# Reordering ScalarE, VectorE, GpSimd and load-queue work inside the feed-forward stages of a one-core decoder step

**Profile.** One profiled execution on the slowest core, in us unless ns is written; L12 is line 12 of the kernel. 1 busy time (PEld: TensorE's weight loads), 2 busy tenths in 40 slices (PEclk: granted clock), 3 DMA queues, 4 the chain that ended last, 5 costly groups with the idle time before them and its releaser, 6 DMA issues.

```text
span 2488.6 us, 52856 instructions
## 1 busy us (share of the span) xinstructions
PE 2385.0 (96%) x21174; PEld 2114.1 (85%) x21174; DVE 1599.3 (64%) x2642; ACT 1020.5 (41%) x1786; POOL 580.7 (23%) x509
## 2 busy tenths in 40 slices
PE   7999999999989999999999999999799999999996
PEld 7999999988877799666657888877799999998885
DVE  6777766665774747677633444453787876666576
ACT  5333333354534747433333333331533333345443
POOL 4444312110052212000000122333543431110005
PEclk9999999999999999999999999999899999999998
DMA  4565523396535444422113022243355552339652
GB/s 157 177 203 176 188 82 116 130 322 203 179 129 152 129 118 125 123 65 62 33 54 116 28 67 70 71 162 133 130 191 200 181 173 86 126 127 317 201 186 85
DMA packets 306656, 346.58 MB, mean 139 GB/s; under 512 B 39633, under 2 KB 206370, under 8 KB 304882
## 3 DMA queue, kind: packets, MB, share of 16 engines
q1 hardware_dynamic: 252946, 286.85, 35.8%
q10 hardware_dynamic: 52256, 53.62, 6.2%
q0 software_dynamic: 1216, 2.80, 0.4%
HBM read 244.25 MB, written 98.41 MB: 138 GB/s over the span
## 4 chain that ended last, share of the span: by engine, by line
PE 86%; DVE 6%; ACT 3%; issue 3%; DMA 1%; POOL 1%; ACTq 0%; POOLq 0%; DVEq 0%; SPq 0%
PE ps_b L626 18%; PE ps_a L626 18%; PE ps_b L639 8%; PE ps_a L639 8%; PE ps_rk L3003 6%; PE ps_pj L1475 4%; PE ps_wo L3798 4%; PE ps_mp L2191 3%; PE ps_mp L2217 2%; PE ps_pj L1457 2%; PE ps_mp L2205 1%; PE ps_rk L3093 1%; PE ps_mp L2176 1%; PE ps_rk L2999 1%; PE ps_rk L3145 1%
## 5 line engine op out<-in xcount | busy, mean ns | idle before, releaser
L626 PE MATMUL ps_b<-X_b,W_b 128*128 128x272 f32 x3696 | 467.3, 289 | 6.3 <-DVE X_b L913 5.8
L626 PEld LDWEIGHTS ps_b<-X_b,W_b 128*128 128x128 f32 x3696 | 466.2, 190 | 7.4 <-DVE X_b L913 6.0
L626 PE MATMUL ps_a<-X_a,W_a 128*128 128x272 f32 x3696 | 465.2, 288 | 3.2 <-DVE X_a L913 1.8
L626 PEld LDWEIGHTS ps_a<-X_a,W_a 128*128 128x128 f32 x3696 | 463.5, 189 | 4.9 <-DVE X_a L913 2.0
L639 PE MATMUL ps_b<-W_b,H_b 128*128 128x512 f32 x924 | 216.9, 392 | 5.7 <-DVE H_b L984 5.7
L639 PE MATMUL ps_a<-W_a,H_a 128*128 128x512 f32 x924 | 216.2, 391 | 5.7 <-DVE H_a L984 5.7
L639 PEld LDWEIGHTS ps_b<-W_b,H_b 128*128 128x128 f32 x924 | 174.7, 189 | 42.7 <-DVE W_b L952 6.1
L639 PEld LDWEIGHTS ps_a<-W_a,H_a 128*128 128x128 f32 x924 | 174.3, 189 | 42.4 <-DVE W_a L952 6.1
L952 DVE TENSOR_TENSOR W_b<-wraw_b,W_b 128x512 fp32r<-128x512 f32 x154 | 124.8, 816 | 69.9 <-ACT W_b L724 69.5
L952 DVE TENSOR_TENSOR W_a<-wraw_a,W_a 128x512 fp32r<-128x512 f32 x154 | 123.0, 804 | 70.4 <-ACT W_a L724 70.1
L724 ACT ACTIVATE W_a<-wraw_a 128x512 fp32r<-128x512 f32 x154 | 95.9, 629 | 165.6 <-PE ps_a L626 64.4
(11 more groups left out here) (495 smaller groups left out, 4451.7 us busy)
## 6 DMA issues: line engine op xcount, KB each, us to landing
hraw_a<-hidden SPq DMA_DIRECT2D x77, 256.0 KB, 3.6
hraw_b<-hidden SPq DMA_DIRECT2D x77, 256.0 KB, 3.8
wraw_pj<-in_w_in SPq DMA_DIRECT2D x28, 512.0 KB, 4.0
wraw_a<-in_ffa_w_gate SPq DMA_DIRECT2D x22, 512.0 KB, 4.8
wraw_a<-in_ffa_w_up SPq DMA_DIRECT2D x22, 512.0 KB, 4.9
hraw_a<-in_ffa_w_down SPq DMA_DIRECT2D x22, 512.0 KB, 5.4
down_sums<-hraw_a SPq DMA_DIRECT2D x11, 1024.0 KB, 6.5
wraw_a<-down_sums SPq DMA_DIRECT2D x44, 256.0 KB, 2.9
```

Source lines behind the costliest of these rows:

```text
L626: last = nc.tensor.matmul(ps[:, bank + p, :PIECE], W[:, n % WC, wp, k * P:(k + 1) * P], operand(i, xp)[:, k, p * PIECE:(p + 1) * PIECE], s ...
```

**Timings so far.**

| what | value |
|---|---|
| time, median of 3 runs | 2491.24 us (2487.84 to 2494.81) |
| profiled execution: its own time / its span | 2491.24 us / 2488.6 us |
| TensorE (PE) busy | 2385.0 us, 96% |
| VectorE (DVE) busy | 1599.3 us, 64% |
| ScalarE (ACT) busy | 1020.5 us, 41% |
| GpSimd (POOL) busy | 580.7 us, 23% |
| PE on the chain that ended last | 86% of the span |
| PE, L626 (up slots): busy, idle before | stage a 465.2 us, 3.2 us; stage b 467.3 us, 6.3 us |
| PE, L639 (down slots): busy, idle before | stage a 216.2 us, 5.7 us; stage b 216.9 us, 5.7 us |
| mean granted clock of TensorE | 0.984 |

**Computes.**

```python
D_MODEL = 1024
D_FF = 2816

def _swiglu(x, w_gate, w_up, w_down):
    return (jax.nn.silu(x @ w_gate) * (x @ w_up)) @ w_down

def _layer(x, pos, shift_buf, wkv0, attend, lp, mp):
    x = _layernorm(ALPHA * x + 0.5 * _swiglu(x, lp['ffa_w_gate'], lp['ffa_w_up'], lp['ffa_w_down']),
                   lp['ln1_g'], lp['ln1_b'])
    m, ckv, kr, wkv, buf = _token_mixer(x, pos, shift_buf, wkv0, attend, **mp)
    x = _layernorm(ALPHA * x + m, lp['ln2_g'], lp['ln2_b'])
    x = _layernorm(ALPHA * x + 0.5 * _swiglu(x, lp['ffb_w_gate'], lp['ffb_w_up'], lp['ffb_w_down']),
                   lp['ln3_g'], lp['ln3_b'])
    return x, ckv, kr, wkv, buf
```

**Change tried.** All of it lies in `ffn`, so that it acts in both stages. SyncE keeps the down weights of the first 11 slots one slot ahead of the hidden loads in its list instead of four. ScalarE sends the sums and makes the first SiLU of a pair at slot 2 of a unit instead of slot 3, and sends the last sums ahead of the down loop instead of in its second step. The split of the sample operands (`token_hi`, `token_lo`) moves from slot 5 of the last unit to behind that unit. VectorE takes the second-half statistics of the last four row tiles in one go ahead of the last products. GpSimd makes the differences of index u in unit u instead of u + 1, and so ahead of one more `hidden_sums`; and it starts the last additions without waiting until all low parts of the hidden operands are made (`hlo_made`).

```diff
--- before.py
+++ after.py
@@ -552,7 +552,7 @@
                 load_h(k)
             loaded = 4
             for s in range(DSLOTS):
-                while loaded < WSLOTS // 2 and down_slot_of(2 * loaded) <= s + (4 if 2 * loaded < 2 * NE else 7):
+                while loaded < WSLOTS // 2 and down_slot_of(2 * loaded) <= s + (1 if 2 * loaded < 2 * NE else 7):
                     load_w(2 * UNITS + loaded)
                     loaded += 1
                 if s + HR < DSLOTS:
@@ -843,9 +843,9 @@
                         silu(e, 3)
                     if i == 0 and g == 0 and e >= 1:
                         send_hidden(e - 1)
-                    if i == 3 and g == 0 and e >= 1:
+                    if i == 2 and g == 0 and e >= 1:
                         send_sums(e - 1)
-                    if g == 0 and i == 3:
+                    if g == 0 and i == 2:
                         silu(e, 0)
                     if g == 0 and i == 5:
                         silu(e, 1)
@@ -854,16 +854,14 @@
                     if u == UNITS - 1 and i in (2, 3, 6):
                         h_hi(2 * min(i - 2, 2))
                         h_hi(2 * min(i - 2, 2) + 1)
-                    if u == UNITS - 1 and i == 5:
-                        token_hi(0)
                     fill(7 * u + i + WC)
+            token_hi(0)
             h_hi(6)
             h_hi(7)
             send_hidden(NE - 1)
+            send_sums(NE - 1)
             k = WC
             for t in range(DSLOTS - HC):
-                if t == 1:
-                    send_sums(NE - 1)
                 while k < WSLOTS and down_slot_of(k - WC) == t:
                     fill(UP + k)
                     k += 1
@@ -1084,9 +1082,8 @@
                     if u == UNITS - 1 and i in (2, 3, 6):
                         h_lo(2 * min(i - 2, 2))
                         h_lo(2 * min(i - 2, 2) + 1)
-                    if u == UNITS - 1 and i == 5:
-                        token_lo(0)
                     fill(7 * u + i + WC)
+            token_lo(0)
             h_lo(6)
             h_lo(7)
             k = WC
@@ -1131,11 +1128,12 @@
                 if t == 6 * NE - 1:
                     for a in range(4):
                         take("u3", a)
+            for p in range(5, NT):
+                half_stats(p, 1)
             for a in range(4):
                 p = 5 + a
                 take("c21", a)
                 half_stats(p, 0)
-                half_stats(p, 1)
                 variance(p)
                 if a >= 1:
                     left(p - 1)
@@ -1183,8 +1181,8 @@
             for u in range(UNITS):
                 if u >= 2 and u % 2 == 0:
                     hidden_sums(u // 2 - 1)
-                if 1 <= u <= NE:
-                    differences(u - 1)
+                if u < NE:
+                    differences(u)
             hidden_sums(NE - 1)
             for a in range(4):
                 wait_taken(pool, "u2", a)
@@ -1201,7 +1199,6 @@
             pool.wait_ge(Q.gb_in.h, Q.gb_in.at(32))
             for p in range(5):
                 right(p)
-            pool.wait_ge(Q.hlo_made.h, Q.hlo_made.at(DSLOTS))
             for a in range(4):
                 wait_taken(pool, "u3", a)
                 pool.wait_ge(Q.res_scaled.h, Q.res_scaled.at(6 + a))
```

**After the run.** Slower: a run takes 5.6% more time than it did.

| | before | after |
|---|---|---|
| time, median (4 runs each) | 2491.15 us (2487.84 to 2494.81) | 2628.73 us (2625.25 to 2635.4) |
| ratio to before, 95% interval | | 1.0555 (1.0526 to 1.0584): 5.5% slower |
| span of the profiled execution | 2488.6 us | 2629.6 us |
| mean granted clock of TensorE | 0.984 | 0.96 |

The account below looks back on a forecast made before the run. TensorE was taken to bound both feed-forward stages, so longer waits add to the end: 2 x (67 + 7 + 6) = 160 us on 2491 us, predicted 2650 us, range 2580 to 2690 us.

Parts of the forecast that it names:

- main term: Up slots: GpSimd's differences made ahead of the hidden sums delay TensorE at five pairs, 67 us for each stage.
- GpSimd's program order: Up slots: sums behind the differences end near 269 instead of 252.85 us; 5 x 13.5 = 67 us for each stage.
- The mis-sized term: Up slots, five pairs a stage: 12 us of standstill and 1 to 2 us of lower clock each, 67 us.
- ScalarE's send at slot 2: Up slots: ScalarE waits for the sums, moving slot 3's snapshot to about 272 us; counted within the 67 us a stage.
- The sample operands: End of the up slots: their low part follows slow VectorE work; about 6 us and 1 us of clock for each stage.
- The tail: Last down slots: splits slowed beside GpSimd's additions, 6.7 us more, less 0.7 us of statistics; 6 us for each stage.
- the earlier SiLU, the load order and the earlier last send: Three smaller moves in both feed-forward stages, put at nothing.

**Why the prediction was right, and where its main term was too large.**

**The main cause: GpSimd's program order.** The prediction was that making the differences one unit earlier puts them, and the wait for their load, ahead of hidden sums that were made first before the change; ScalarE would wait for the sums, TensorE for ScalarE, five times in each stage. So it was. In the changed kernel GpSimd was idle 18.28 us ahead of one set of differences, waiting for their load, and for the last 10.3 us of that time all the hidden blocks lay finished whose sums stood behind; TensorE then stood still 10.71 us. Ten such waits make 100.4 us, and half-clock stretches behind them 18.5 us more (busy time of the up slots 465.2 to 474.0 and 467.3 to 477.0 us). With only the differences moved in the kernel before, the time rose by 4.36% (4.07 to 4.65%), with five standstills a stage of 8.6 us on average; with only the differences moved back in the changed kernel, 1.09% of the 5.55% were left.

The Trainium skill, page "TensorE: Matmul & The Clock Gate", section "Architectural detail: the array is 16× 32×32, not 1× 128×128", says "GPSIMD is per-Q7 strict FIFO", that is, each of GpSimd's cores takes its queue first in, first out. The trace agrees: GpSimd was idle for those 10.3 us with the sums' inputs ready.

**The mis-sized term.** The prediction put this term at 67 us a stage, five times 12 us of standstill and 1.5 us of lower clock; measured were 60.6 and 57.4 us, standstills of 10.4 us on average in stage a and 9.6 in stage b, and 1.8 to 1.9 us of lower clock for each. The landing of the load was right: in the changed kernel it came at 304.56 us, 3.1 us ahead of the time at which slot 5 was due (318.41 less 10.71), and before at 256.73, some 2.8 us ahead of a slot 5 at about 259.5. The durations were not. The prediction took 6.41 us for the differences and 5 to 7 for the sums, as they run beside a busy VectorE; but VectorE had been idle since 301.45 us, 3.1 us before the differences began, because ScalarE, held in its send at slot 2, filled no weights. Beside the idle VectorE the differences took 5.35 us and the four sums 5.04 (309.86 to 314.90). With only the differences moved, and the send still at slot 3, VectorE was at work for part of the differences, and the same set took 6.16 us. So it forecast 2650 us where 2628.73 were measured; the error of some 16 us in this term is most of the 21 us between them.

**ScalarE's send at slot 2.** The prediction counted it into the chain, since the snapshot of slot 3 then comes behind the send. By itself the move measured nothing (ratio 1.0012, interval 0.9998 to 1.0025), but on top of GpSimd's order the ten standstills are 100.4 us instead of 85.8 with that order alone. The send is harmless as long as the sums are early, and in the traces it passes their lateness on one slot sooner when they are late; the two moves were not run together without the others.

**The sample operands.** Predicted 6 us of wait and 1 us of clock a stage; measured 5.3 us of wait, and 8.2 and 6.8 us for the stretch. The prediction's reason held: their low part fell behind VectorE's work of the last unit, which runs beside GpSimd's last sums, and took 2.54 us instead of 1.48.

**The tail.** Predicted 6.7 us more of waiting and 0.7 us of statistics given back; measured 6.0 and 6.1 us more (11.7 and 11.8 against 5.7), and 13.1 instead of 13.8 us from the last down product to the end. VectorE's splits took 1.74 us each beside GpSimd's additions instead of 0.68. With nothing but GpSimd's wait for the hidden operands' low parts removed from the kernel before, TensorE's wait ahead of the last seven slots was 11.8 and 11.7 us, too, and the time rose by 0.54% (0.36 to 0.71%), 13.6 us between the medians, for two stages.

The Trainium skill, page "SBUF — State Buffer", section "Who interferes with whom", says that a VectorE instruction with two SBUF inputs contends with a GpSimd instruction that reads SBUF, and one with at most one such input, outside the 2-port performance modes, does not. The trace agrees: the splits with both inputs in SBUF went from 0.68 to 1.74 us, while four VectorE sums that read one input from PSUM took 2.47 us together both with GpSimd idle and with the additions begun beside them.

**What stays open.** The stretch between the stages was 3.4 us shorter than before. The change touches little of it (the last statistics of stage a), and over six profiled executions, one of each kernel, it ranged from 1024.1 to 1034.6 us, so no part of the difference is put on it. The prediction put the earlier SiLU, the load order and the earlier last send at nothing; the last two were not run by themselves. With only the differences moved back in the changed kernel, which keeps all three, the up slots still took 3.2 and 2.5 us more than before, and what of that belongs to which move was not tested.

**What to carry to other kernels.**

Put work on an in-order engine by the time at which its inputs arrive, not by the unit it belongs to: one item that waits for a load holds everything behind it, however long that has been ready. Look for whom the held work serves: here four sums of 1.26 us on an engine that is busy 21% of the time stopped the engine that sets the pace. And a wait that looks idle on an off-path engine may be what keeps it from slowing a critical neighbour; price its removal by the neighbour's durations beside that engine.

**What the runs showed of the hardware that was not expected.**

The additions and the splits slow each other: eight additions took 12.51 us beside six splits instead of 9.96 us alone, and a split 1.74 us instead of 0.68. A standstill of 5.3 us was followed by the lower clock level, too: the four sample matmuls behind it took 2.07 us instead of 1.07, and the granted clock was 0.50 for the 4 us from 566.05 and 1.00 in the 3 us from 573.00.
